# Two token blocks of a transformer on one core: combine, norms and transposes by tiles, second gate at the experts' eviction, memory products inside the expert loop

### Which function is being tuned?

```python
def first_block(x, c, ...):
    cond = jax.nn.silu(c)
    for i in range(DEPTH):
        mod = cond @ ada_w[i] + ada_b[i]
        sh1, sc1, g1, sh2, sc2, g2 = jnp.split(mod[:, None, :], 6, axis=-1)
        h = rms_norm(x, norm1_g[i]) * (1.0 + sc1) + sh1
        y = diff_attention(h, ...) if i % 2 == 0 else stick_breaking_attention(h, ...)
        x = x + g1 * y
        h = rms_norm(x, norm2_g[i]) * (1.0 + sc2) + sh2
        y = hierarchical_moe(h, ...)
        x = x + g2 * y
    return rms_norm(x, final_norm_g)

def hierarchical_moe(h, w_group, b_group, w_expert, b_expert, w_gate, w_up, w_down):
    g_logits = xf @ w_group + b_group                  # 4 groups, the best one is taken
    e_all = (xf @ w_expert).reshape(N, 4, 8) + b_expert
    ...                                                # top 2 of its 8 experts
    weights = (g_w * e_w).reshape(-1)
    # per assignment: (silu(x @ w_gate[e]) * (x @ w_up[e])) @ w_down[e], weighted, added per token

def memory_cross_attention(hn, mem, norm_mem, wq, wk, wv, wo):
    memn = rms_norm_2(mem, norm_mem)
    k = (memn @ wk).reshape(B, M, MEM_HEADS, MEM_HEAD_DIM)
    v = (memn @ wv).reshape(B, M, MEM_HEADS, MEM_HEAD_DIM)
    ...
```

### Which lines change?

Five things are changed.

1. The router's weights are stationary. `logit_products` makes the logits by feature, 36 rows of 512 tokens, even chunks into the rows from 0 and odd ones into the rows from 64 of one PSUM bank. Its four steps stand between the last tile's transposes. ACT and DVE copy the two halves to `by_feature`, and four small matmuls with a constant of two stacked identities bring the sum back by token. Ranks and counts come from five matmuls that add up in one bank. POOL clears its buffer ahead of the table, and the first gather reads the table itself.
2. Four norms (`first2` of both layers, `first1` of layer 1, `final` after layer 1) are done tile by tile: a root for each tile, the scale inside `attn_out` and `combine` (`tile_normed`, one tile behind the sums), and the transposes of tiles 0 to 2 first, the last tile's eight behind them. The first `mix` norm has this order of transposes too.
3. The gate g2 is multiplied at the experts' eviction, on DVE, where ACT copied; `combine` has two DVE operations a tile, straight into X.
4. The memory's keys and values are made inside the expert loop, which is cut in three on PE and ACT (after 4 pairs the keys, after 8 the values), in PSUM banks 5 and 6.
5. SP starts the stores of the normed rows (ahead of parts 8 to 11), the modulation's columns of layer 1 behind them, the product's unit 0 during the last pair, then the reads of `y_rows`, then unit 1 and the final gain. ACT and DVE round unit 0 ahead of `combine`.

The core of the diff:

```diff
+def by_tile(kind, arg):
+    return (kind, arg) in (("norm", ("first1", 1)), ("final", 0)) or kind == "norm" and arg[0] == "first2"
...
-        "xq": XH, "xkv": XH + MT, "xattn": 3 * XH * T, "xtrans": XH, "x_out": 8,
+        "xq": XH, "xkv": 0, "xattn": 3 * XH * T, "xtrans": XH, "x_out": 8,
...
+                            for t in range(T):
+                                sp.wait_ge(xn_ready, normed.tiles_before + t + 1)
+                                sp.dma_start(xn_d[t * P:(t + 1) * P, :], XN[:, t, :]).then_inc(xn_stored, 16)
...
+                    sp.wait_ge(s.used, 2 * PARTS * later_pairs + (product.load % SLOTS + 1) * 2)
+                    load_early(product, [0])
                     sp.wait_ge(expert_banks_over, 2 * (layer + 1))
+                    sp.wait_ge(experts_over, layer + 1)
+                    for t in range(T):
+                        for j in range(2):
+                            sp.dma_start(Y2[j][:, t, :], y_d[j * S + t * P:j * S + (t + 1) * P, :]).then_inc(rows_back[t], 16)
...
+                    for k in (2 * m, 2 * m + 1):
+                        last = pe.matmul(bank(n)[HALF_ROWS[k % 2], :], RW[:, k, :], HT[:, k, :], start=m == 0, stop=m == KD // 2 - 1, skip_group_check=True)
...
+                        order = [(t, k) for chunks in (early, range(KD - 2, KD)) for t in range(T - 1) for k in chunks]
+                        for t, k in order + [(T - 1, k) for k in range(KD)]:
...
+                            last = pe.transpose(bank(n)[:, t * P:(t + 1) * P], rows[:, t, lane_columns(stage, k)], ident)
...
+                                if stage.arg[0] == "first2" and k % 2 and k > 1:
+                                    logit_products(stage_of("route", stage.arg[1]), k // 2 - 1)
...
+                    with pe.Fori(0, KEYS_AFTER) as b:
+                        pair(b)
+                    memory_keys()
+                    with pe.Fori(KEYS_AFTER, VALUES_AFTER) as b:
+                        pair(b)
+                    memory_values()
+                    with pe.Fori(VALUES_AFTER, n_pairs) as b:
+                        pair(b)
...
-                            act.copy(YB, PS[:, 4, :]).then_inc(s.y_out, 1)
...
+                    for t in range(T):
+                        pool.wait_ge(sumsq_ready, stage.scaled + t + 1)
+                        rstd(1, D, 1e-6, rstd_ready, t)
...
+                    settle(pool.memset(XG, 0.0))
...
+                    gather(TABI[:, 0, 0:1])
...
+                    if normed.kind == "final":
+                        dve.wait_ge(gain_in, 16)
+                        dve.scalar_tensor_tensor(X[:, t, :], X[:, t, :], RSTD[:, t:t + 1], GB[:, 0, :], ALU.mult, ALU.mult).then_inc(final_written, 1)
+                    else:
+                        dve.tensor_scalar(XN[:, t, :], X[:, t, :], RSTD[:, t:t + 1], None, ALU.mult).then_inc(xn_ready, 1)
...
+                            dve.tensor_tensor(YB, PS[:, 4, :], G2, ALU.mult).then_inc(s.y_out, 1)
...
+                    unit_low_half(next_product(stage), 0)
                     for t in range(T):
                         dve.wait_ge(rows_back[t], 32 * (layer + 1))
...
-                        settle(dve.scalar_tensor_tensor(y1, y2, WTS[:, 1, t:t + 1], y1, ALU.mult, ALU.add))
-                        settle(dve.tensor_tensor(y1, y1, GB[:, 1, :], ALU.mult))
-                        dve.tensor_tensor(X[:, t, :], X[:, t, :], y1, ALU.add).then_inc(residual_written, 1)
+                        settle(dve.scalar_tensor_tensor(X[:, t, :], Y2[0][:, t, :], WTS[:, 0, t:t + 1], X[:, t, :], ALU.mult, ALU.add))
+                        dve.scalar_tensor_tensor(X[:, t, :], Y2[1][:, t, :], WTS[:, 1, t:t + 1], X[:, t, :], ALU.mult, ALU.add).then_inc(residual_written, 1)
+                        if t:
+                            tile_normed(next_normed(stage), t - 1)
+                    tile_normed(next_normed(stage), T - 1)
```

More of the change, by code:

```diff
@@ L269, in plan_stages @@
         plan[-1].splits_before = KD * sum(stage.units > 0 for stage in plan[:-1])
-        scaled += kind in ("norm", "memory", "final")
+        scaled += T if by_tile(kind, arg) else kind in ("norm", "memory", "final")
         grouped += (kind in ("otrans", "latent_up")) + GH * (kind == "gla")
@@ L284, in plan_stages @@
             residual = ("fills", fill)
-        if kind in ("combine", "final"):
+        if (kind, arg) == ("final", 0):
+            residual = ("finals", T)
+        elif kind in ("combine", "final"):
             updates += T
@@ L792, in load_early @@
                     loaded_early.add(u)
-            def stage_of(kind, layer):
-                return next(stage for stage in plan if (stage.kind, stage.arg) == (kind, layer))
             for stage in plan:
@@ L1174, in _ @@
                 if stage.kind == "route":
-                    free_wait(pe, f0)
-                    pe.wait_ge(router_in, 96 * (layer + 1))
-                    for k in range(KD):
-                        drained_wait(pe, f0 - KD + k)
+                    fill_done(logit_products(stage, KD // 2 - 1), f0)
+                    free_wait(pe, f0 + 1)
+                    pe.wait_ge(even_logits_out, layer + 1)
+                    drained_wait(pe, f0)
+                    rows = slice(0, HD + OUTS)
@@ L1180, in _ @@
                     for t in range(T):
-                        for k in range(KD):
-                            last = pe.matmul(bank(f0)[:, t * 36:t * 36 + 36], HT[:, k, t * P:(t + 1) * P], RW[:, k, :], start=k == 0, stop=k == KD - 1)
-                    fill_done(last, f0)
-                    free_wait(pe, f0 + 1)
+                        last = pe.matmul(bank(f0 + 1)[:, t * OUTS:(t + 1) * OUTS], RT("by_feature")[rows, t * P:(t + 1) * P], const("both_halves")[rows, :], start=True, stop=True)
@@ L1186, in _ @@
+                    fill_done(last, f0 + 1)
+                    ranks = bank(f0 + 2)[:, 0:(T + 1) * EXPERTS]
+                    free_wait(pe, f0 + 2)
                     pe.wait_ge(assigned, layer + 1)
                     a = RT("assigned")
+                    pe.matmul(ranks, const("before"), a.rearrange("p t n -> p (t n)"), start=True, stop=False, skip_group_check=True)
                     for t in range(T):
-                        for j in range(t + 1):
-                            pe.matmul(bank(f0 + 1)[:, t * EXPERTS:(t + 1) * EXPERTS], const("before") if j == t else ones, a[:, j, :], start=j == 0, stop=j == t)
@@ L1191, in _ @@
-                    for t in range(T):
-                        last = pe.matmul(bank(f0 + 1)[:, T * EXPERTS:(T + 1) * EXPERTS], ones, a[:, t, :], start=t == 0, stop=t == T - 1)
-                    fill_done(last, f0 + 1)
+                        later = ranks[:, (t + 1) * EXPERTS:].rearrange("p (t n) -> p t n", n=EXPERTS)
+                        last = pe.matmul(later, ones, a[:, t, :].unsqueeze(1).to_broadcast([P, T - t, EXPERTS]), start=False, stop=t == T - 1, skip_group_check=True)
+                    fill_done(last, f0 + 2)
@@ L2005, in _ @@
                         drained(dve.tensor_copy(MOD_ROW[0], bank(plan[0].fill)), plan[0].fill)
-                    if product:
+                    if product and stage.arg not in (("first1", 1), ("mix", 0)):
                         unit_low_half(product, 0)
```

225 lines of the change are left out of this document (135 added, 90 removed).

### What did one profiled run look like?

The page is one execution under the profiler, slowest core; times in us unless marked ns, Lnnn a source line. Parts: engine busy times, 40 slices in busy tenths (PEclk is TensorE's granted clock), DMA queues, the critical chain, the costliest instruction groups (busy, mean ns, idle before and its releaser), DMA issues.

```text
span 2710.1 us, 34806 instructions
## 1 busy us (share of the span) xinstructions
PE 2307.2 (85%) x13048; PEld 1511.2 (56%) x13048; DVE 1050.7 (39%) x1887; ACT 639.8 (24%) x1239; POOL 274.5 (10%) x496
## 2 busy tenths in 40 slices
PE   4988686977777889998787877777999999999997
PEld 2874365534333458655444344334787875787764
DVE  2237734322222252662422222223435624336614
ACT  3214510100000042551100000002425313425313
POOL 0000101211111100000121221221000000000000
PEclk9999886999999989997899999999999799999799
DMA  6248835999999832115699999996121020221021
GB/s 236 93 156 339 316 139 194 420 420 420 420 420 420 334 128 96 63 79 217 244 420 420 420 419 420 420 419 258 63 83 63 1 109 10 94 83 63 1 78 39
DMA packets 132155, 612.18 MB, mean 226 GB/s; under 512 B 28132, under 2 KB 28166, under 8 KB 72282
## 3 DMA queue, kind: packets, MB, share of 16 engines
q1 hardware_dynamic: 114064, 579.20, 53.1%
q0 software_dynamic: 11456, 16.88, 1.7%
q10 hardware_dynamic: 6544, 14.85, 1.4%
HBM read 604.51 MB, written 26.26 MB: 233 GB/s over the span
## 4 chain that ended last, share of the span: by engine, by line
PE 52%; DMA 31%; DVE 10%; issue 2%; ACT 2%; ACTq 1%; SPq 1%; POOL 0%; DVEq 0%; POOLq 0%
DMA normed_by_feature<-in_expert_w_up 29%; PE banks L1010 8%; PE banks L1012 8%; PE banks L1011 8%; PE banks L1236 5%; PE banks L1171 4%; PE banks L1038 2%; PE banks L1254 2%; PE banks L1378 1%; DVE normed_by_token L2109 1%; PE banks L967 1%; PE banks L1366 1%; PE banks L1182 1%; PE banks L991 1%; ACTq L1494 1%
## 5 line engine op out<-in xcount | busy, mean ns | idle before, releaser
L1236 PE MATMUL banks<-weight_ring,scratch 128*64 128x256 f32 x3264 | 395.6, 387 | 119.4 <-DMA weight_ring<-in_expert_w_gate 73.9
L1236 PEld LDWEIGHTS banks<-weight_ring,scratch 128*64 128x64 f32 x3264 | 226.8, 138 | 314.4 <-DMA weight_ring<-in_expert_w_gate 111.3
L1010 PE MATMUL banks<-weight_ring_rounded,scratch_rounded 128*128 128x512 f32 x704 | 279.3, 397 | 8.7 <-issue 3.3
L1012 PE MATMUL banks<-weight_ring_rounded,scratch_rounded 128*128 128x512 f32 x704 | 275.8, 392 | 0.0
L1011 PE MATMUL banks<-weight_ring_rounded,ormed_by_feature_rounded 128*128 128x512 f32 x704 | 275.6, 391 | 0.0
L2284 DVE TENSOR_SCALAR scratch<-scratch 128x256 f32<-128x256 f32 x68 | 20.0, 294 | 568.7 <-ACT scratch L1678 568.7
L1958 DVE TENSOR_TENSOR weight_ring_rounded<-weight_ring,weight_ring_rounded 128x4096 fp32r<-128x4096 f32 x26 | 115.0, 4424 | 220.7 <-ACT weight_ring_rounded L1477 220.7
L1236 PE MATMUL banks<-normed_by_feature,scratch 128*64 128x256 f32 x1088 | 130.8, 384 | 40.0 <-DMA normed_by_feature<-in_expert_w_up 40.0
L1010 PEld LDWEIGHTS banks<-weight_ring_rounded,scratch_rounded 128*128 128x128 f32 x704 | 133.2, 189 | 44.3 <-issue 10.7
L1012 PEld LDWEIGHTS banks<-weight_ring_rounded,scratch_rounded 128*128 128x128 f32 x704 | 133.1, 189 | 28.2
L1011 PEld LDWEIGHTS banks<-weight_ring_rounded,ormed_by_feature_rounded 128*128 128x128 f32 x704 | 133.3, 189 | 26.3
(11 more groups left out here) (346 smaller groups left out, 3342.6 us busy)
## 6 DMA issues: line engine op xcount, KB each, us to landing
weight_ring<-in_expert_w_gate SPq DMA_DIRECT2D x136, 1024.0 KB, 26.5
weight_ring<-in_expert_w_up SPq DMA_DIRECT2D x68, 1024.0 KB
weight_ring<-in_expert_w_down SPq DMA_DIRECT2D x68, 1024.0 KB, 27.4
normed_by_feature<-in_expert_w_up SPq DMA_DIRECT2D x68, 1024.0 KB
normed_by_token<-in_expert_w_down SPq DMA_DIRECT2D x68, 1024.0 KB, 27.8
weight_ring<-in_ada_w SPq DMA_DIRECT2D x20, 2048.0 KB, 12.3
weight_ring<-in_w_in SPq DMA_DIRECT2D x12, 2048.0 KB, 8.6
weight_ring<-in_diff_w_in SPq DMA_DIRECT2D x6, 2048.0 KB, 8.7
```

The source lines that it names most:

```text
L1010: pe.matmul(out_ap, left_high, right_high, start=i == 0, stop=False)
L1012: last = pe.matmul(out_ap, left_high, right_low, start=False, stop=i == KD - 1)
L1236: last = pe.matmul(PS[ROWS * half:ROWS * (half + 1), 1 + n // 2, 0:HIDDEN // 2], XGT[:, j, h, :], w[:, j, HIDDEN // 2 * half:HIDDEN // 2 * ...
```

### How fast was the old version?

| what | us |
|---|---|
| median of 3 runs | 2708.27 (2708.03 to 2712.4) |
| the profiled execution | 2711.95 |
| its span | 2710.1 |
| PE busy | 2307.2 (85%) |
| DVE busy | 1050.7 (39%) |
| ACT busy | 639.8 (24%) |
| POOL busy | 274.5 (10%) |

### What did the forecast say?

The expert loop was taken as paced by its weight transfers, with serial stretches before and behind it; savings 17.0 + 17.0 + 12.3 + 10.3 = 56.6 off 2711.95 give 2655.4, less 3.7 is 2652 us (2637 to 2670).

### What happened to the run time?

New time over old: 0.9751, so faster.

| what | before | after | forecast |
|---|---|---|---|
| median, us | 2709.87 (4 runs) | 2642.45 (2640.27 to 2645.19, 4 runs) | 2652 (2637 to 2670) |
| ratio to before | 1 | 0.9751 (0.9734 to 0.9768) | 0.979 |
| span of the profiled execution | 2710.1 | 2638.2 | 2653.5 |

What follows compares the result with a forecast made beforehand.

Steps and rivals of the forecast that it cites:

- The loop: Expert loops: PE's 14 us stops for the memory's keys and values hide behind weight transfers, put at 0.
- R4: Rival, expert loops: PE's stops are not hidden, costing 56 us; 2708, no change; 4%.
- A: Layer 0, attention's output to the expert loop: 17.0 us saved (14.5 to 20).
- C: Layer 1, attention's output to the expert loop: 17.0 us saved (14.5 to 20).
- the logits: Router ahead of the expert loop: products end at 400.2, and DVE starts on them 11.5 us earlier (10.2 to 13.6).
- R1: Rival, router: the two halves of the logits run one after another, about 4 us lost a layer; 2660; 12%.
- B: Layer 0, scatter's end to the next product's first matmul: 12.3 us saved (8.5 to 15.4).
- D: Layer 1, scatter to the projection: 10.3 us saved (7 to 15.5).
- the wait for the final gain: Layer 1 combine: DVE's final scale of tile 0 waits for the gain, loaded behind the reads, until about 1880.
- R2: Rival, layer 1 behind the scatter: the final gain lands with or before the reads, saving 14.6 there; 2647; 10%.
- R3: Rival, combine: DVE's sums hold up POOL's roots, or reads land as late as now, 6 us more; 2658; 12%.
- R5: Rival, products behind the loops: PE's clock stays at half, costing 230 us; 2882, slower; 3%.

Runs made afterwards that it cites:

- before, with the reads first: The kernel before, with the next product's two early weight units loaded only when the reads of y have landed: 2688.99 us, 0.9933.
- the two experiments on the order of the transfers: Both early weight units behind the reads of y in the kernel before: 2688.99 us, 0.9933; ahead of them in the changed kernel: 2658.96 us, 0.981.
- the run with halves: The changed kernel with the final gain ahead of the reads and unit 0 rounded in two halves on ACT and DVE: 2638.88 us, 0.9741.

### Why was the prediction right, and by how much it fell short?

The sign, what bounds the kernel and the places were right, and the time lies in the range; the median came 9.6 us below the forecast, 2 of which two runs of one kernel differ by.

**The loop.** "I put them at 0" was right: the loops have the same length with stops of 14 and of 1.8 us, and PE has caught up after four blocks, as worked out. R4 is out. But costing the move at nothing was half the truth, for it is also worth some 8 us (8.3 by the first median of the changed kernel, 6.1 by the second, 8.1 by the gaps): had the products stayed behind the loop, they would have become the late thing there.

**A and C.** The ranks came out as summed (from the logits' arrival to the ranks' 12.08 before and 8.35 after, 3.7 against 3.8), the gather at 1.6 against 1.7. The term that was too small was the logits: I took their end at 400.2 between 398.0 (full clock) and 401.4, and it was 398.1. I had taken a clock between its two levels; but transposes by tiles leave PE no pause of the kind that preceded them before (5.07 us in layer 0), and the clock stayed at 1.00. That pause isn't what slowed the logits before, though: in the run where PE waits for the last tile it is there, and the logits still run at 1.00. Before, the clock had come back by 400 and fell a second time, at the narrow logits themselves; why, no run here shows. The halves ran side by side (R1 is out), at 0.265 a piece instead of 0.216.

How far A and C exceed the forecast is best read from the last residual sum of the attention, since what lies ahead of it differs between profiled executions by 2 us. In the chain of before, layer 0, it is

```profile
388.58 0.70 DVE residual L2152
```

and in that of the changed kernel

```profile
387.93 0.70 DVE residual L2229
```

From its start to the first gate matmul there are, in us:

| | layer 0 | layer 1 |
|---|---|---|
| before | 61.3 | 61.6 |
| before, with the reads first | 61.3 | 58.6 |
| changed | 42.7 | 43.1 |

In the eight experiments that leave this stretch of the changed kernel alone it is 42.6 to 42.8 and 43.0 to 43.3. So A is worth 18.6, the 1.6 above the forecast being the logits (13.4 instead of 11.5), and the other 0.6 of the table lie ahead of the change. C is worth 18.5 or 15.5: the logits of before took 12.67 us at a mean clock of 0.55 in the one run and 10.16 at 0.70 in the other, so for C the forecast lies between.

**B and D.** Here the step failed that took the scatter's end, 944.1 in the earlier trace rows, as given. I saw that the reads would have the queue for themselves, and gave them the shorter landing; I did not ask what the same 4 MB did to the scatter ahead of the reads. It fell from 8.0 and 7.3 us to 2.4 in both layers, some 5 us each, and the two experiments on the order of the transfers show that as the cause. Against the gain stood what I had not seen either: unit 0 is issued in the last pair but lands 28.6 us later behind the parts, so its rounding, not the first tile of y, started the combine in layer 0 (1.3 us by the run with halves). From the loop's end the combine started at 11.0 instead of the 15.1 of my sum, and its last scale ended at 26.5 instead of 30.1. B's 16.0 lies above the 15.4 that I had as its upper bound, and without the late unit 0 it would lie further above: that the whole time stayed in its range owes something to errors of both signs.
In D the wait for the final gain was right in kind and size: DVE waited, until 20.0 us behind the loop's end where I had 23.9, the difference being the scatter again; without it the gap is 2.4 to 3.5 shorter, against the 4.3 of R2.

**R3.** POOL's root of one column takes 0.54 alone and 1.59 beside DVE's sums, and the step ahead of it 1.17 instead of 0.19. So POOL is held up at three of four tiles, as the Trainium skill, "GPSIMD Engine Reference", section 8, has it for DVE operations with two SBUF inputs. But DVE waited little for it, since the scale stands one tile behind the sums: 0.47, 0.44 and 0.44 us at the three tiles in layer 0, 1.35 in all. That is twice the 0.7 that I had in B, and far from the 6 of the rival. No run here took the contention away, so this rests on the rows alone.

**R5.** The clock is at 0.50 behind the loop, as feared, but at 1.00 from 943 on. It costs the last transposes some 1.3 us, an estimate: twenty pieces took 3.95, where the twelve at 387, at the full clock, took 1.59; I had 0.9.

### What carries over to other kernels?

When a stretch behind a loop is made of a small store and its reading back, look at what is queued beside them: here large loads that were merely early cost some 9 us at each of two places, more than a whole DVE operation a tile (5 us), and only their order had to change. A move that costs nothing where the work goes can still be worth its length where the work came from, once something else there is made faster. And an early load is early only if its queue is: one issued behind two blocks of weights landed 28.6 us later and became the next thing waited for.

### What did the runs show of the hardware?

- Two matmuls into different halves of the array's columns overlap at 0.265 us a piece of 512 columns, against 0.45 in one half, both at the full clock.
- A pause of 4.45 us dropped the granted clock to 0.50 only after PE had begun to work again, and it was back at 1.00 some 4 us later; after 16.6 us of steady work the clock held for the first two tiles' transposes and fell in the pause ahead of the third's. In the kernel before, it was back at 1.00 when the logits began and fell to 0.50 at 404, while their 64 pieces of 36 columns ran one behind another.
- A scatter of one block of rows landed 2.4 to 2.8 us after its issue at the end of a loop with no load of 2 MB issued just ahead of it, and 6.6 to 8.0 us beside two such loads; inside the loops, beside the weight parts, the median is 6.6 too.
